# Column groups, a merged product and row groups for the sample tokens' matmuls in a hybrid decoder step

## The chip, the cores and the metric

The kernel runs on one core of a Trainium2 chip. The metric is device time in microseconds; before the change the median of three runs is 3350.75 (3350.13 to 3359.12).

## What is computed

One step of a two-layer decoder, in fp32, for 1024 prompt tokens and 64 sample tokens (8 sequences of 8 tokens, each with a state or cache of its own). Layer 0 is a gated delta rule with 8 heads, layer 1 a differential attention with 8 heads; an MLP of width 4096 follows each. Two parts of it matter here.

```python
# delta rule, per head; prompt in chunks, a sample sequence is one chunk of 8 with its own state s
u = u_c - einsum("bhcd,bhdv->bhcv", w_c, s)
o = einsum("bhcd,bhdv->bhcv", q_c, s) + einsum("bhce,bhev->bhcv", a_c, u)
s = s * e_c[..., None, None] + einsum("bhcd,bhcv->bhdv", k_c, u)

# attention, per head and for each of two maps m; a sample sequence sees 256 cached keys and its own 8
s = concatenate([einsum("bqhmd,bkhmd->bhmqk", q, k) for k in keys]) * B_HD ** -0.5
p = softmax(where(mask, s, min)); a = p[:, :, 0] - lam * p[:, :, 1]
```

## The kernel before

Five engine programs run side by side and wait for each other on counting semaphores; TensorE's (PE's) order of work is written out by hand. PSUM has 8 banks `PS[:, b, :]`. The large projections run as three single-pass products on split operands (`x_hi`, `x_lo`, `w_hi`, `w_lo`) in slabs of 128 output columns, with 3 groups of 364 or 360 tokens. Small products are plain fp32, which the trace shows as two records (and two weight loads) each.

**Delta stage.** For each head `delta_pre_tensor` and `delta_levels_tensor` prepare the chunks and invert the triangular matrices. Then `delta_window_tensor` (L996) interleaves the scan over 8 prompt chunks and the sample chunk with the projection slabs s = 1, 2, 3 of the next head, 8 steps k each: a scan step, then the slab's nine products of step k. In the last head there is no next head, so the scan stands alone.

The sample chunk has its 8 states, 128x128 each, in `SB8`, loaded by SP. In the order of PE's queue:

- `scan_sample_w` (L921) multiplies each batch's state with that batch's 8 columns of W into bank 7: batches 0 to 3 at s = 2, k = 7, batches 4 to 7 at s = 3, k = 0, behind `scan_o` of chunk 7.
- `scan_sample_u` (L929) adds the value part at s = 3, k = 1. ScalarE copies the result (L1148), PE transposes it (`scan_sample_t`, L943, at k = 2), ScalarE scales and copies it again (L1152).
- `scan_sample_q` (L934) multiplies the same states with 8 columns of decayed q into bank 3: batches 0 to 3 at k = 1, 4 to 7 at k = 2.
- `scan_sample_o` (L948, k = 3) adds the part within the chunk; ScalarE copies it to `OR` (L1159).
- GpSimd makes `u_by_batch` (L1542) from U and scales the states by their decay (L1546); `scan_sample_state` (L953, k = 6) forms the update, two products of 512 columns over 64 rows into banks 5 and 4, which VectorE adds (L1339).

`pe_norm` (L744) makes the sums of squares for the key norm (k = 2, 4, 5) and the output norm (k = 7 and twice behind the window) in banks 6 and 7; its third call waits for ScalarE's logarithm of the first (`norm_ln`, L1069). W lies over the memory of the inverse's work tile, decayed q has a tile of its own.

**Attention stage.** The body of `att_tensor` (L2282) does one head: transposes of cached keys, keys and values, the sample scores, then the prompt scores tile by tile, interleaved with the next head's projection. For the sample scores `QZ` holds, for each batch, a 128-wide block of weights that is zero but for that batch's 8 queries of both maps; 8 products accumulate into bank 4 (L2330), rows ordered by map, batch, query. One product with all queries adds the sample's own keys (L2333), one adds the mask (L2334). VectorE then takes the row maximum (L2772); the softmax follows, and `sample_combine` (L2340) joins both maps with the matrix `CM`, made from `STK` and the per-row factor `LC`. VectorE fills `QF` and `QZ` at the head's start with four copies (L2739, L2740).

Of the kernel before, what the change touches and what calls it, by code (L numbers as in the profile page):

```python
# [23 lines left out]
P = 128  # L24
# [93 lines left out]
def program(nc, x_prompt, x_sample, cache_k, cache_v, page_table, state_delta, state_conv,  # L118
# [318 lines left out]
    QD = mem.tensor("q_decayed", [P, UW])  # L437
# [6 lines left out]
    TU = mem.tensor("inverse_pair", [P, 2, U, HB])  # L444
    a_u = mem.at
# [17 lines left out]
    WT = Region(a_t).tensor("w_t", [P, U, P])  # L463
# [457 lines left out]
    def scan_sample_w(pe, h, first, last):  # L921

        if first == 0:
            pe.wait_ge(d_si, 16 * h + 16)
        for b in range(first, last):
            nc.tensor.matmul(PS[:, 7, b * NQ:(b + 1) * NQ], SB8[:, b, :], WT[:, U - 1, b * NQ:(b + 1) * NQ],
                             start=(b == 0), stop=False, skip_group_check=True)

    def scan_sample_u(pe, h):  # L929
        last = U - 1  # L930
        nc.tensor.matmul(PS[:, 7, 0:P], VB[:, last, :], UI[:, last, :], start=False, stop=True,
                         skip_group_check=True).then_inc(d_pu.sem, 1)

    def scan_sample_q(pe, h, first, last):  # L934

        if first == 0:
            pe.wait_ge(d_uc.sem, d_uc.at(h, U - 1))
        for b in range(first, last):
            nc.tensor.matmul(PS[:, 3, b * NQ:(b + 1) * NQ], SB8[:, b, :],
                             QD[:, (U - 1) * P + b * NQ:(U - 1) * P + (b + 1) * NQ],  # L940
                             start=(b == 0), stop=False, skip_group_check=True)
# [6 lines left out]
    def scan_sample_o(pe, h):  # L948
        pe.wait_ge(d_uc.sem, d_uc.at(h))
        nc.tensor.matmul(PS[:, 3, 0:NS], U8[:, :], ATT[0:NS, U - 1, 0:NS], start=False, stop=True,  # L950
                         skip_group_check=True).then_inc(d_po.sem, 1)

    def scan_sample_state(pe, h):  # L953
        last = U - 1
        pe.wait_ge(d_uz.sem, d_uz.at(h, 1))
        pe.wait_ge(d_st.sem, d_st.at(h, U - 1))
        for half in range(2):
            mm = nc.tensor.matmul(PS[:, 5 - half, :], KD[0:NS, last, :], UZ[:, 4 * half:4 * half + 4, :],
                                  start=True, stop=True)
        mm.then_inc(d_ps.sem, 1)  # L960
# [35 lines left out]
    def delta_window_tensor(pe, h, g):  # L996

        for s in range(1, 4):
            if g is not None:
                n = in_slab(g, s)  # L1000
                pe.wait_ge(w_lo.sem, w_lo.at(n.n))
            for k in range(KC):
                if s == 1 and k % 2 == 0:
                    scan_u(pe, h, k // 2)
                elif s == 1:
                    scan_o(pe, h, k // 2)
                elif s == 2 and k == 0:
                    scan_u(pe, h, 4)
                elif s == 2 and k >= 2 and k % 2 == 0:
                    scan_o(pe, h, 3 + k // 2)  # L1010
                elif s == 2 and k >= 3:
                    scan_u(pe, h, 4 + k // 2)
                elif s == 3 and k == 0:
                    scan_o(pe, h, 7)
                    scan_sample_w(pe, h, 4, NB)
                elif s == 3 and k == 1:
                    scan_sample_u(pe, h)
                    scan_sample_q(pe, h, 0, 4)
                elif s == 3 and k == 2:
                    scan_sample_t(pe, h)  # L1020
                    scan_sample_q(pe, h, 4, NB)
                elif s == 3 and k == 3:
                    scan_sample_o(pe, h)
                elif s == 3 and k == 6:
                    scan_sample_state(pe, h)
                elif s == 3 and k == 7:
                    pe_norm(pe, o_pe, o_sq, o_ln, h, 0)
                if g is not None:
                    if s == 2 and 4 <= k < 7:
                        pe_norm(pe, q_pe, q_sq, q_ln, 2 * g, k - 4)  # L1030
                    if s == 3 and k == 2:
                        pe_norm(pe, q_pe, q_sq, q_ln, 2 * g + 1, 0)
                    if s == 3 and k == 3:
                        tail_tensor(pe, h, g)
                    if s == 3 and 4 <= k < 6:
                        if k == 4:
                            pe.wait_ge(a_tc.sem, a_tc.at(g))
                        pe_norm(pe, q_pe, q_sq, q_ln, 2 * g + 1, k - 3)
                if s == 2 and k == 7:
                    if g is not None:  # L1040
                        pe.wait_ge(q_ln.sem, q_ln.at(2 * g, 2))
                    scan_sample_w(pe, h, 0, 4)
                if g is not None:
# [102 lines left out]
    def sample_u_t_scalar(act, h):  # L1146
        act.wait_ge(d_pu.sem, d_pu.at(h, U))
        nc.scalar.activation(U8T[:, :], PS[:, 7, 0:P], ACT.Copy).then_inc(d_uc.sem, 1)  # L1148
# [5 lines left out]
    def o_scalar(act, h, t):  # L1154
        act.wait_ge(d_po.sem, d_po.at(h, t + 1))
        if t == 0:
# [3 lines left out]
                             PS[:, 4 if t < U - 1 else 3, 0:w], ACT.Copy).then_inc(d_oc.sem, 1)  # L1160
# [811 lines left out]
    QZ = mem.tensor("q_by_batch", [P, NB * (P + NQ)])  # L1972
# [16 lines left out]
    MASKF = Region(ks1_at).tensor("masks_f32", [P, 4 * P + NS])  # L1989
# [44 lines left out]
    NBC = 10  # L2034
# [33 lines left out]
    def att_sync(sp):  # L2068
# [4 lines left out]
        mask = np.zeros((P, 4 * P + NS), np.float32)  # L2073
# [5 lines left out]
        q, k = (np.arange(P) % NS)[:, None], np.arange(NS)[None, :]  # L2079
        mask[:, 4 * P:] = np.where((q // NQ == k // NQ) & (k % NQ <= q % NQ), 0.0, NEG)  # L2080
        for dst, a, name in ((COS[:, :], tables[:, 0], "c_cos"), (SIN[:, :], tables[:, 1], "c_sin"),
                             (BO64[:, :], np.kron(np.eye(2), np.ones((B_HD, B_HD))), "c_map_ones"),
                             (STK[:, :], np.concatenate([np.eye(NS)] * 2), "c_stack"),
# [194 lines left out]
    def att_tensor(pe):  # L2278
# [3 lines left out]
        def body(j, a):  # L2282
# [45 lines left out]
            pe.wait_ge(b_pc.sem, b_pc.at(h))  # L2328
            for b in range(NB):
                nc.tensor.matmul(PS[:, 4, 0:PAST], QZ[:, b * P:(b + 1) * P],  # L2330
                                 KCT[:, NPG * b:NPG * (b + 1), :].rearrange("p n c -> p (n c)"),
                                 start=(b == 0), stop=(b == NB - 1))
# [325 lines left out]
    def att_vector(dve):  # L2658
        def constants():
            dve.wait_ge(b_in, 16 * 6)  # L2660
            nc.vector.memset(MIX[:, :, T:TP], 0.0).then_inc(b_ct.sem, 1)
            nc.vector.memset(QZ[:, :], 0.0).then_inc(b_ct.sem, 1)
# [6 lines left out]
            nc.vector.tensor_copy(LC[0:NS, :], ONES[0:NS, 0:1]).then_inc(b_ct.sem, 1)  # L2669
            nc.vector.tensor_copy(LC[NS:P, :], LAM[NS:P, 0:1]).then_inc(b_ct.sem, 1)  # L2670
# [58 lines left out]
        def body(j, a):  # L2729
# [6 lines left out]
            for m in range(2):  # L2736
                r = map_rows(m)
                q = Q[r, SEQ:T]
# [264 lines left out]
```

## Time and profile before

| | us |
|---|---|
| median of the runs | 3350.75 |
| profiled execution | 3356.4 |
| its span, first to last instruction | 3354.6 |
| PE busy | 3249.9 (97%) |
| VectorE, ScalarE, GpSimd busy | 1511.4, 1130.7, 686.8 |
| mean granted TensorE clock | 0.979 |

The profiled execution took 3356.4 us, 1.8 more than its span. Busy time is the union of an engine's records. A PE record's duration includes its way through the array, so neighbours overlap; what a product costs the queue is the distance from its start to the next start. The delta heads lie from about 100 to 890 us, the first MLP from there to 1780, the attention heads from 1826 to 2490, the second MLP behind them.

### The profile page before, as it was taken

To read this page: it belongs to the slowest core of one execution; us is meant where nothing else is said; L and a number is where in the kernel's file an instruction comes from. 1 tells how busy PE (TensorE), PEld (TensorE's weight loads), DVE (VectorE), ACT (ScalarE), POOL (GpSimd) and SP (SyncE) were. 2 spreads that over 40 slices of the span, in tenths; PEclk is the share of its full clock that TensorE was granted. 3 is DMA by queue.
4 is the path that set the end of the run, shared out by engine and by line. 5 is a ranking of instruction groups with operands and counts; after the bars stand their busy time and mean duration, and the time that the engine had idled before them with its cause. 6 is when DMAs were issued, how large, how long until landed. Compare 5 with 4: busy or idle time off the path is not lost. (4 is left out here: it accounts for less than half of the span.)

```text
span 3354.6 us, 56314 instructions
## 1 busy us (share of the span) xinstructions
PE 3249.9 (97%) x23761; PEld 3112.1 (93%) x23761; DVE 1511.4 (45%) x2296; ACT 1130.7 (34%) x2103; POOL 686.8 (20%) x549
## 2 busy tenths in 40 slices
PE   8999999999899999999998999999989999999998
PEld 7999999898799999999998888888789999999998
DVE  5566655665372223222244555555655222233222
ACT  4455544555313111111123454444532211111111
POOL 1223122222023112211112111111113211111210
PEclk9999999999799999999999999999989999999999
DMA  3111111101011111111113222222201111111111
GB/s 110 27 34 28 40 28 35 35 25 34 27 45 45 45 45 45 45 45 45 42 45 92 62 62 62 62 61 61 55 23 41 51 41 45 41 45 51 45 45 66
DMA packets 255520, 157.62 MB, mean 47 GB/s; under 512 B 10036, under 2 KB 251974, under 8 KB 255270
## 3 DMA queue, kind: packets, MB, share of 16 engines
q1 hardware_dynamic: 255270, 154.01, 15.9%
q8 instruction: 190, 3.11, 0.4%
q14 instruction: 60, 0.49, 0.0%
HBM read 133.33 MB, written 18.42 MB: 45 GB/s over the span
## 5 line engine op out<-in xcount | busy, mean ns | idle before, releaser
L203 PE MATMUL ps<-x_hi,w_hi 128*128 128x364 f32 (+1 forms) x2157 | 501.4, 340 | 0.6 <-DVE w_lo L193 0.6
L193 DVE TENSOR_TENSOR w_lo<-w_raw,w_hi 128x1024 fp32r<-128x1024 f32 x200 | 290.1, 1451 | 447.7 <-ACT w_hi L189 447.7
L189 ACT ACTIVATE w_hi<-w_raw 128x1024 fp32r<-128x1024 f32 x200 | 211.6, 1058 | 794.0 <-PE ps L203 582.9
L203 PE MATMUL ps<-x_lo,w_hi 128*128 128x364 f32 (+1 forms) x2157 | 474.7, 328 | 0.0
L203 PE MATMUL ps<-x_hi,w_lo 128*128 128x364 f32 (+1 forms) x2157 | 472.6, 327 | 0.0
L203 PEld LDWEIGHTS ps<-x_hi,w_hi 128*128 128x128 f32 x2157 | 369.1, 188 | 21.7 <-issue 5.3
L203 PEld LDWEIGHTS ps<-x_lo,w_hi 128*128 128x128 f32 x2157 | 372.9, 188 | 0.0
L203 PEld LDWEIGHTS ps<-x_hi,w_lo 128*128 128x128 f32 x2157 | 372.4, 188 | 0.0
L1902 DVE TENSOR_TENSOR acc<-ps,acc 128x1092 f32<-128x1092 f32 x128 | 165.6, 1294 | 437.1 <-PE ps L203 437.1
L183 POOL TENSOR_TENSOR w_raw<-w_raw,params 128x1024 f32<-128x1024 f32 x120 | 235.5, 1966 | 567.6 <-DMA w_raw<-in_w_up 267.5
L203 PE MATMUL ps<-hidden_hi,w_hi 128*128 128x364 f32 (+1 forms) x1536 | 339.2, 329 | 0.0
L203 PE MATMUL ps<-hidden_hi,w_lo 128*128 128x364 f32 (+1 forms) x1536 | 338.4, 328 | 0.0
L203 PE MATMUL ps<-hidden_lo,w_hi 128*128 128x364 f32 (+1 forms) x1536 | 338.3, 328 | 0.0
L1922 POOL TENSOR_TENSOR hidden_lo<-tmp,hidden_hi 128x1092 fp32r<-128x1092 f32 x64 | 163.0, 2546 | 794.0 <-ACT hidden_hi L1871 794.0
L203 PEld LDWEIGHTS ps<-hidden_lo,w_hi 128*128 128x128 f32 x1536 | 266.4, 189 | 0.0
L203 PEld LDWEIGHTS ps<-hidden_hi,w_hi 128*128 128x128 f32 x1536 | 266.2, 188 | 0.0
L203 PEld LDWEIGHTS ps<-hidden_hi,w_lo 128*128 128x128 f32 x1536 | 266.1, 188 | 0.0
L1869 ACT ACTIVATE tmp<-tmp 128x1092 f32<-128x1092 f32 x64 | 71.5, 1117 | 412.1 <-DVE tmp L1891 412.1
L1891 DVE SCALAR_TENSOR_TENSOR tmp<-ps,rstd 128x1092 f32<-128x1092 f32 x64 | 82.9, 1296 | 238.3 <-PE ps L203 230.2
L2159 PE MATMUL ps<-x_hi,w_hi 128*128 128x364 f32 (+1 forms) x504 | 175.6, 348 | 0.7 <-DVE mix L2675 0.7
L2159 PE MATMUL ps<-x_hi,w_lo 128*128 128x364 f32 (+1 forms) x504 | 165.1, 328 | 0.0
L2159 PE MATMUL ps<-x_lo,w_hi 128*128 128x364 f32 (+1 forms) x504 | 165.0, 327 | 0.0
(379 smaller groups left out, 5329.5 us busy)
## 6 DMA issues: line engine op xcount, KB each, us to landing
w_raw<-in_w_up SPq DMA_DIRECT2D x64, 512.0 KB, 3.9
w_raw<-in_w_down SPq DMA_DIRECT2D x64, 512.0 KB, 3.4
w_raw<-in_w_in_a SPq DMA_DIRECT2D x32, 512.0 KB, 4.1
w_raw<-in_w_kv SPq DMA_DIRECT2D x16, 512.0 KB, 3.7
cache_pages<-in_cache_k SPq DMA_DIRECT2D x128, 64.0 KB, 1.9
cache_pages<-in_cache_v SPq DMA_DIRECT2D x128, 64.0 KB, 1.9
x_in<-in_x_prompt SPq DMA_DIRECT2D x8, 512.0 KB, 5.5
state_sample<-in_state_delta SPq DMA_DIRECT2D x8, 512.0 KB, 4.1
```

The lines of the kernel that those rows point to most:

```text
L183: nc.gpsimd.tensor_tensor(RAW[s.slot][:, :, :], RAW[s.slot][:, :, :], gain(g).unsqueeze(2).to_broadcast([P, KC, P]), ALU.mult).then_inc(w_ ...
L189: nc.scalar.activation(WH[s.slot][:, :, :], RAW[s.slot][:, :, :], ACT.Copy).then_inc(w_hi.sem, 1)
L193: nc.vector.tensor_tensor(WL[s.slot][:, :, :], RAW[s.slot][:, :, :], WH[s.slot][:, :, :].bitcast(F32), ALU.subtract).then_inc(w_lo.sem, 1)
L203: mm = nc.tensor.matmul(PS[:, bank + g, 0:WIDTH[g]], wt, x[:, k, g * GRP:g * GRP + WIDTH[g]], start=(k == 0 and t == 0), stop=(k == chunks ...
L1869: nc.scalar.activation(t, t, ACT.Square).then_inc(self.hid.sem, 1)
L1891: nc.vector.scalar_tensor_tensor(grouped(TMP[up][:, :]), banks(3 * op), 0.0, grouped(RSTD[:, :]), ALU.max, ALU.mult).then_inc(self.free.se ...
L1902: nc.vector.tensor_tensor(grouped(ACC[:, m, :]), banks(3 * ((op + a) % 2)), grouped(ACC[:, m, :]), ALU.add).then_inc(self.free.sem, 1)
L1922: nc.gpsimd.tensor_tensor(HID[par][1][:, s, :], TMP[up][:, :], HID[par][0][:, s, :].bitcast(F32), ALU.subtract).then_inc(self.lo.sem, 1)
L2159: mm = nc.tensor.matmul(PS[:, bank, 0:WIDTH[g]], w[s.slot][:, k, :], x[:, k, g * GRP:g * GRP + WIDTH[g]], start=(k == 0 and t == 0), stop= ...
```

## The change

The sample scores use weight blocks of 32 columns: batch b writes partitions 32 (b mod 4) to 32 (b mod 4) + 31 of bank 4, where batches b and b + 4 accumulate into the same 32 rows with their 16 queries in different halves. The rows' order changes with it, and the mask, `STK` and `LC` follow.

In the delta window one product per batch multiplies the state with W's and q's 8 columns at once (a moving operand of 2 x 8 columns, for which both now lie in one tile), into columns 0 to 127 and 128 to 255 of bank 3. Batches 0 to 3 come at s = 3, k = 0 behind `scan_o`, batches 4 to 7 at k = 1 ahead of `scan_sample_u`. The update's two products each take only the 32 rows that belong to their four batches.

```diff
-    QD = mem.tensor("q_decayed", [P, UW])
+    mem.at = a_t + 2 * UW * 4
-    WT = Region(a_t).tensor("w_t", [P, U, P])
+    WQ = Region(a_t).tensor("w_t_and_q_decayed", [P, 2, UW])
+    WT = WQ[:, 0, :].rearrange("p (u c) -> p u c", u=U)
+    QD = WQ[:, 1, :]
...
-    def scan_sample_w(pe, h, first, last):
+    def scan_sample_wq(pe, h, first, last):
         if first == 0:
             pe.wait_ge(d_si, 16 * h + 16)
+            pe.wait_ge(d_uc.sem, d_uc.at(h, U - 1))
+        sums = PS[:, 3, 0:2 * P].rearrange("p (a c) -> p a c", a=2)
         for b in range(first, last):
-            nc.tensor.matmul(PS[:, 7, b * NQ:(b + 1) * NQ], SB8[:, b, :], WT[:, U - 1, b * NQ:(b + 1) * NQ],
+            c = (U - 1) * P + b * NQ
+            nc.tensor.matmul(sums[:, :, b * NQ:(b + 1) * NQ], SB8[:, b, :], WQ[:, :, c:c + NQ],
                              start=(b == 0), stop=False, skip_group_check=True)
...
-        nc.tensor.matmul(PS[:, 7, 0:P], VB[:, last, :], UI[:, last, :], start=False, stop=True,
+        nc.tensor.matmul(PS[:, 3, 0:P], VB[:, last, :], UI[:, last, :], start=False, stop=True,
...
-    def scan_sample_q(pe, h, first, last):
...
-        nc.tensor.matmul(PS[:, 3, 0:NS], U8[:, :], ATT[0:NS, U - 1, 0:NS], start=False, stop=True,
+        nc.tensor.matmul(PS[:, 3, P:P + NS], U8[:, :], ATT[0:NS, U - 1, 0:NS], start=False, stop=True,
...
-            mm = nc.tensor.matmul(PS[:, 5 - half, :], KD[0:NS, last, :], UZ[:, 4 * half:4 * half + 4, :],
+            r = slice(half * NS // 2, (half + 1) * NS // 2)
+            mm = nc.tensor.matmul(PS[:, 5 - half, :], KD[r, last, :], UZ[r, 4 * half:4 * half + 4, :],
                                   start=True, stop=True)
...
                 elif s == 3 and k == 0:
                     scan_o(pe, h, 7)
-                    scan_sample_w(pe, h, 4, NB)
+                    scan_sample_wq(pe, h, 0, 4)
                 elif s == 3 and k == 1:
+                    scan_sample_wq(pe, h, 4, NB)
                     scan_sample_u(pe, h)
-                    scan_sample_q(pe, h, 0, 4)
                 elif s == 3 and k == 2:
                     scan_sample_t(pe, h)
-                    scan_sample_q(pe, h, 4, NB)
...
-                if s == 2 and k == 7:
-                    if g is not None:
-                        pe.wait_ge(q_ln.sem, q_ln.at(2 * g, 2))
-                    scan_sample_w(pe, h, 0, 4)
...
-    QZ = mem.tensor("q_by_batch", [P, NB * (P + NQ)])
+    QZ = mem.tensor("q_by_batch", [P, 2, P + 2 * NQ])
...
-    NBC = 10
+    NBC = 9
...
+        row = np.arange(P)
+        second = row % (2 * NQ) // NQ
+        token = (4 * (row % 32 // (2 * NQ)) + row // 32) * NQ + row % NQ
...
-                             (STK[:, :], np.concatenate([np.eye(NS)] * 2), "c_stack"),
+                             (STK[:, :], np.eye(NS)[token], "c_stack"),
...
+            queries = QZ[:, :, :].rearrange("p a c -> p (a c)")
             for b in range(NB):
-                nc.tensor.matmul(PS[:, 4, 0:PAST], QZ[:, b * P:(b + 1) * P],
+                rows = slice(32 * (b % 4), 32 * (b % 4) + 32)
+                nc.tensor.matmul(PS[rows, 4, 0:PAST], queries[:, 32 * b:32 * b + 32],
                                  KCT[:, NPG * b:NPG * (b + 1), :].rearrange("p n c -> p (n c)"),
-                                 start=(b == 0), stop=(b == NB - 1))
+                                 start=(b < 4), stop=(b >= 4))
...
-            nc.vector.tensor_copy(LC[0:NS, :], ONES[0:NS, 0:1]).then_inc(b_ct.sem, 1)
-            nc.vector.tensor_copy(LC[NS:P, :], LAM[NS:P, 0:1]).then_inc(b_ct.sem, 1)
+            nc.vector.scalar_tensor_tensor(LC[:, :], MASKF[:, 4 * P + NS:4 * P + NS + 1], LAM[:, 0:1],
+                                           MASKF[:, 4 * P + NS + 1:4 * P + NS + 2], ALU.mult, ALU.add).then_inc(b_ct.sem, 1)
...
-                nc.vector.tensor_copy(QF[r, m * NS:(m + 1) * NS], q)
+                nc.vector.tensor_copy(
+                    QF[r, :].rearrange("p (b a c) -> p a b c", b=4, a=2)[:, :, :, m * NQ:(m + 1) * NQ], q)
                 ins = nc.vector.tensor_copy(
-                    QZ[r, :].rearrange("p (b c) -> p b c", b=NB)[:, :, m * NS:m * NS + NQ],
-                    q.rearrange("p (b q) -> p b q", b=NB))
+                    QZ[r, :, 0:P].rearrange("p a (b c) -> p a b c", b=4)[:, :, :, m * NQ:(m + 1) * NQ], q)
```

ScalarE's copies of U and of the sample output (L1148, L1159) read the new places in bank 3. The mask's constant grows by the two columns that `LC` is made from.

## Rows read from the trace of the kernel before

**Rows 1.** Busy time of each engine by stage: PE, PEld, DVE, ACT, POOL, clock, DMA.
```profile
180.20:282.00 101.80, 99.84 (x1090) 92.52 (x1089) 63.48 (x119) 50.86 (x103) 26.83 (x30) 1.00 0.12 33
870.30:907.90 37.60, 29.66 (x97) 23.61 (x98) 12.39 (x14) 18.27 (x25) 3.74 (x2) 0.50 0.11 31
2074.40:2157.60 83.20, 81.44 (x553) 72.89 (x553) 46.52 (x102) 41.17 (x110) 15.10 (x20) 0.96 0.23 62
2119.60:2126.40 6.80, 6.40 (x22) 4.68 (x23) 3.87 (x4) 3.67 (x10) 2.39 (x2) 0.50 0.37 104
```

**Rows 2.** PE's groups by line and form: busy us, mean ns | idle before.
```profile
L2330 PE MATMUL ps<-cache_keys_t,q_by_batch 128*128 128x256 f32 x128 | 29.1, 380 | 0.4 <-DVE q_by_batch L2740 0.4
L958 PE MATMUL ps<-u_by_batch,k_decayed 64*128 64x512 f32 x32 | 17.6, 675 | 0.3 <-POOL u_by_batch L1542 0.3
L926 PE MATMUL ps<-w_t,state_sample 128*128 128x8 f32 x128 | 16.8, 258 | 0.0
```

**Rows 3.** PE's timeline, sample scores of attention head 3: start, us, what.
```profile
2074.45 3.62 PE L2330 MATMUL ps<-cache_keys_t,q_by_batch 128*128 128x256 f32 x16
2077.91 0.33 PE L2333 MATMUL ps<-k_odd,q_all_batches 128*128 128x64 f32 x2
```

**Rows 4.** PE's timeline in the same head, into and out of row groups.
```profile
2088.04 0.33 PE L2159 MATMUL ps<-x_lo,w_hi 128*128 128x364 f32 x1
2088.21 0.33 PE L2159 MATMUL ps<-x_hi,w_lo 128*128 128x364 f32 x1
2088.47 0.70 PE L2192 MATMUL ps<-k_odd,q_odd 64*128 64x256 f32 x4
2089.00 0.39 PE L2195 MATMUL ps<-k_odd,q_odd 64*128 64x128 f32 x4
...
2089.43 0.43 PE L2159 MATMUL ps<-x_hi,w_hi 128*128 128x360 f32 x1
2089.70 0.32 PE L2159 MATMUL ps<-x_lo,w_hi 128*128 128x360 f32 x1
```

**Rows 5.** VectorE's timeline behind the sample scores; in brackets its idle time.
```profile
2078.30 0.49 DVE L2772 TENSOR_REDUCE softmax_scalars<-ps 128x1 f32<-128x320 f32 x1 [2.23 <-PE ps L2334]
```

**Rows 6.** PE's timeline in delta head 0, s = 3, k = 1 and 2.
```profile
185.65 0.38 PE L931 MATMUL ps<-inverse_t,v_scaled 128*128 128x128 f32 x2
185.87 0.96 PE L939 MATMUL ps<-q_decayed,state_sample 128*128 128x8 f32 x8
186.68 0.75 PE L203 MATMUL ps<-x_hi,w_hi 128*128 128x364 f32 x3
...
188.25 0.27 PE L946 MATMUL ps<-ident,u_sample_t 128*128 128x128 f32 x1
...
189.17 0.86 PE L752 MATMUL ps<-squares,ones 128*128 128x364 f32 x2
```

**Rows 7.** ScalarE's timeline in the same window.
```profile
186.24 1.11 ACT L1067 ACTIVATE squares<-k_t 128x1092 f32<-128x1092 f32 x1
...
202.53 1.28 ACT L355 ACT_TABLE_LOAD   x1
203.82 0.47 ACT L1071 ACTIVATE head_rstd<-ps 128x364 f32<-128x364 f32 x1
```

**Rows 8.** PE's timeline at the end of that window.
```profile
197.98 1.98 PE L958 MATMUL ps<-u_by_batch,k_decayed 64*128 64x512 f32 x4
...
203.60 0.77 PE L752 MATMUL ps<-squares,ones 128*128 128x364 f32 x2
204.35 0.57 PE L752 MATMUL ps<-squares,ones 128*128 128x364 f32 x1
```

**Rows 9.** Timeline of PE and ScalarE in the last delta head.
```profile
886.07 0.36 ACT L1152 ACTIVATE u_sample<-ps,head_scalars 64x128 f32<-64x128 f32 x1 [1.54 <-PE ps L946]
887.47 0.69 PE L950 MATMUL ps<-attn_t,u_sample 64*128 64x64 f32 x2
888.46 3.78 PE L958 MATMUL ps<-u_by_batch,k_decayed 64*128 64x512 f32 x4 [0.30 <-POOL u_by_batch L1542]
```

More of the change, by code:

```diff
@@ L930, in scan_sample_u @@
         last = U - 1
-        nc.tensor.matmul(PS[:, 7, 0:P], VB[:, last, :], UI[:, last, :], start=False, stop=True,
+        nc.tensor.matmul(PS[:, 3, 0:P], VB[:, last, :], UI[:, last, :], start=False, stop=True,
                          skip_group_check=True).then_inc(d_pu.sem, 1)
-    def scan_sample_q(pe, h, first, last):
[L936 to L941, printed above, removed]
     def scan_sample_t(pe, h):
@@ L1147, in sample_u_t_scalar @@
         act.wait_ge(d_pu.sem, d_pu.at(h, U))
-        nc.scalar.activation(U8T[:, :], PS[:, 7, 0:P], ACT.Copy).then_inc(d_uc.sem, 1)
+        nc.scalar.activation(U8T[:, :], PS[:, 3, 0:P], ACT.Copy).then_inc(d_uc.sem, 1)
     def sample_u_scalar(act, h):
@@ L1159, in o_scalar @@
         nc.scalar.activation(OR[:, t * P:t * P + w],
-                             PS[:, 4 if t < U - 1 else 3, 0:w], ACT.Copy).then_inc(d_oc.sem, 1)
+                             PS[:, 4, 0:w] if t < U - 1 else PS[:, 3, P:P + w], ACT.Copy).then_inc(d_oc.sem, 1)
     def delta_first_window_scalar(act):
@@ L1988, in program @@
     PGT = Region(cw_at).tensor("page_numbers", [1, NB * NPG], I32)
-    MASKF = Region(ks1_at).tensor("masks_f32", [P, 4 * P + NS])
+    MASKF = Region(ks1_at).tensor("masks_f32", [P, 4 * P + NS + 2])
     KCT = Region(probs1_at).tensor("cache_keys_t", [P, NB * NPG, P])
@@ L2072, in att_sync @@
         tables = rope_tables()
-        mask = np.zeros((P, 4 * P + NS), np.float32)
+        mask = np.zeros((P, 4 * P + NS + 2), np.float32)
         q, k = np.arange(P)[:, None], np.arange(P)[None, :]
@@ L2078, in att_sync @@
                 mask[:, (2 * n + part) * P:(2 * n + part + 1) * P] = np.concatenate([rows, rows])
-        q, k = (np.arange(P) % NS)[:, None], np.arange(NS)[None, :]
-        mask[:, 4 * P:] = np.where((q // NQ == k // NQ) & (k % NQ <= q % NQ), 0.0, NEG)
+        row = np.arange(P)
+        second = row % (2 * NQ) // NQ
+        token = (4 * (row % 32 // (2 * NQ)) + row // 32) * NQ + row % NQ
+        q, k = token[:, None], np.arange(NS)[None, :]
+        mask[:, 4 * P:4 * P + NS] = np.where((q // NQ == k // NQ) & (k % NQ <= q % NQ), 0.0, NEG)
+        mask[:, 4 * P + NS], mask[:, 4 * P + NS + 1] = second, 1 - second
         for dst, a, name in ((COS[:, :], tables[:, 0], "c_cos"), (SIN[:, :], tables[:, 1], "c_sin"),
                              (BO64[:, :], np.kron(np.eye(2), np.ones((B_HD, B_HD))), "c_map_ones"),
-                             (STK[:, :], np.concatenate([np.eye(NS)] * 2), "c_stack"),
+                             (STK[:, :], np.eye(NS)[token], "c_stack"),
                              (MASKF[:, :], mask, "c_masks")):
@@ L2661, in constants @@
             nc.vector.memset(MIX[:, :, T:TP], 0.0).then_inc(b_ct.sem, 1)
-            nc.vector.memset(QZ[:, :], 0.0).then_inc(b_ct.sem, 1)
+            nc.vector.memset(QZ[:, :, :], 0.0).then_inc(b_ct.sem, 1)
             nc.vector.memset(QF[:, :], 0.0).then_inc(b_ct.sem, 1)
@@ L2737, in body @@
                 r = map_rows(m)
-                q = Q[r, SEQ:T]
-                nc.vector.tensor_copy(QF[r, m * NS:(m + 1) * NS], q)
+                q = Q[r, SEQ:T].rearrange("p (a b q) -> p a b q", a=2, b=4)
+                nc.vector.tensor_copy(
+                    QF[r, :].rearrange("p (b a c) -> p a b c", b=4, a=2)[:, :, :, m * NQ:(m + 1) * NQ], q)
                 ins = nc.vector.tensor_copy(
-                    QZ[r, :].rearrange("p (b c) -> p b c", b=NB)[:, :, m * NS:m * NS + NQ],
-                    q.rearrange("p (b q) -> p b q", b=NB))
+                    QZ[r, :, 0:P].rearrange("p a (b c) -> p a b c", b=4)[:, :, :, m * NQ:(m + 1) * NQ], q)
             ins.then_inc(b_qz.sem, 1)
```

## The prediction

> **What bounds the kernel now.** I read the busy time by stage first. In one delta head TensorE (PE) is busy 99.84 of 101.80 us, in one attention head 81.44 of 83.20 [rows 1]; no other engine comes near. So a product taken off PE's queue is worth its time on that queue, unless PE then meets something that it used to arrive behind. Two stretches differ: the last delta head, where the granted clock is 0.50 (1.2 of 2.4 GHz) and PE is busy 29.66 of 37.60 us, and the attention stretches in which the clock falls, one of which is the fourth of [rows 1].
>
> Next the groups by form, for what the change touches [rows 2]. All are fp32, and each such product shows as two records. The means (380, 675 and 258 ns) overlap, so I price by distances between starts in the timeline.
>
> **Part 1, attention's sample scores.** Eight products of 256 columns, 16 records, run from 2074.45 to 2077.91: 3.46 us, 0.216 a record [rows 3]. The weights are 128 wide and mostly zeros. After the change there are again 16 records of 256 columns, but each fills 32 of the array's 128 columns, and four groups write different partitions of the same bank. If the four groups run side by side, the stretch is 16/4 x 0.216 = 0.86 us.
>
> No row of before has column groups that share all rows. The nearest are products in two row groups [rows 4]: four records of 64x256 take 2088.47 to 2089.00, 0.53 us, where one after another they would take 4 x 0.216 = 0.86. So two groups do run side by side. The same rows price a switch of shape: the step into the pair is 0.26 where records stand 0.17 apart, the first four records take 0.10 more than 0.43, and on the way back the first record takes 0.27 in place of 0.17. That is 0.2 going in, and I take 0.2 coming out. From both sides the new stretch is thus 0.86 (four groups, no switch) to 3.46 + 0.4 = 3.86 (no overlap, two switches). I take 0.86 + 0.4 = 1.26, as the row-group rows are nearest. Saving: 2.2 us a head, 17.6 in eight.
>
> The Trainium skill (TensorE: Matmul & The Clock Gate, Part 3) gives a measured 2.38 times for three column tiles. By that figure scaled to four, an estimate, the stretch would be about 1.1 + 0.4 us and the saving 15.7; no run here shows it.
>
> What waits behind the scores is VectorE's maximum, which stands idle 2.23 us for them [rows 5]; it moves forward with them, and the products of the next key slab cover the softmax as before. The four small copies that build the queries remain four; VectorE makes them well ahead of the scores except in head 0, where PE waits 0.4 us for them once [rows 2]. The smaller memset, one copy less for the combining scalars and the wider mask table are one-time work ahead of head 0, with VectorE waiting behind them: nothing.
>
> **Part 2, delta's sample products.** Before, W takes 8 products of 8 columns and q another 8, in groups of four. One group of 8 records lasts from 185.87 to 186.68, 0.81 us, 0.10 a record [rows 6], and the restart behind it costs 0.08 more (0.75 for the next three records, which end in 0.66 elsewhere). The 128-column product ahead of it also steps 0.11 a record (185.65 to 185.87), so the step is the weights' and not the columns'. Sixteen columns in place of 8 should be free; the upper bound is 0.11, the step at 128 columns, or 0.2 us a head. Two groups fewer remove 1.7 us a head from PE's queue.
>
> The order changes too. W's first four move from in front of the chunk-7 output to behind it, and the second four behind nine slab products; the U product thus has 0.89 us less ahead of it and 0.89 more, and starts where it did (185.65). The wait that the new function takes is the one that the chunk-7 output already took. The state's landing is waited for later than before. ScalarE's copy of U reads another bank, at the same moment. GpSimd's two products on U and on the state, and the store behind them, can only start earlier; PE waits for them at the update alone. Behind it the transpose (188.25) moves to about 187.4 and the key-norm sum (189.17) to about 187.5, each past one q group less or two. Its input is ScalarE's square, which ends at 186.24 + 1.11 = 187.35 [rows 7], a cover of only 0.1 us. That is late next; if it holds, the 1.7 us stays to the end of the window, for ScalarE there waits for PE.
>
> **Part 3, the state update.** Its four records of 512 columns occupy 1.98 us, some 0.43 each [rows 8]. In two row groups, by [rows 4], the two products overlap and 0.86 us goes. I cost this at nothing in heads 0 to 6. Behind it ScalarE runs a chain of its own: the table load at 202.53, then the first logarithm of the output norm, from 203.82 to 204.29 [rows 7]. PE's second sum starts at 203.60 and occupies 0.6, and its third, which waits for that logarithm, starts at 204.35 [rows 8]. PE already waits there a little over 0.1 us; what the update gives back turns into a wait of about 1 us at this place. Bounds: 0 to 0.86 a head.
>
> In the last delta head nothing covers the chain. The sample output starts at 887.47, though its input was ready at 886.07 + 0.36 = 886.43: q's second group stood ahead [rows 9]. That gives 1.0 us. The update there takes 3.78 us at 1.2 GHz, of which up to 1.7 goes; ScalarE's chain leaves about 1. Together 2.
>
> **Sum.** 17.6 + 7 x 1.7 + 2.0 = 31.5 us. The profiled execution took 3356.4 us (its span 3354.6), so it would take 3324.9. The median of the runs shown is 3350.75, 5.65 below that execution; I set the forecast against the median: 3319.
>
> **Rivals.**
>
> *Two column groups at a time.* If the first records of a group start only behind both records of the group before, 16 records take 9 steps: 9 x 0.216 + 0.4 = 2.34, a saving of 1.1 a head, 9 in all, and the time is 3328. Against it: in row groups four records of 256 columns took 0.53, where this order would give 3 x 0.216 + 0.1 = 0.75 [rows 4]. For it: there the rows differ, here they are shared. The Trainium skill (TensorE: Matmul & The Clock Gate, Part 3) says that products start and end in the order of the program and that a weight load overlaps a running product only where the row groups differ; by that rule it would come out so, and the trace disagrees for row groups. Chance 0.15.
>
> *The column groups don't overlap*, so that the change doesn't do what it says: 3.86 against 3.46, 0.4 lost a head, 3.2 in all. Delta's 13.9 remain, 10.7 net: 3340. Nothing in the trace excludes it. Chance 0.18.
>
> *ScalarE takes delta's gain back.* The cover of 0.1 us [rows 6, 7] fails, and the key-norm sum waits as long as the q groups did. 17.6 + 2.0 remain: 3331. Against it: the square is done by a chain that starts ahead of the change's place and doesn't move. Chance 0.08.
>
> *The clock, on the other side.* In the fourth row of [rows 1] PE is busy 6.40 of 6.80 us and still has 1.2 GHz. If thinner work (32 columns of the array, a wait of 1 us more in delta) lets the clock fall for 6.8 us more in each of 15 heads, each loses 3.4: 51 - 31.5 = 19.5 us slower, 3370. It decides from a loss of 41.5 us, 5.5 us more at the low level in each head. Against it: the new stretches are a microsecond long, and delta's head stood at 1.00 [rows 1]. For it: head lengths shift, so where the falls come may change either way. Chance 0.05.
>
> **How the numbers follow.** The forecast case, four groups side by side, has 0.54. A change of about 0.3% (10 us) is what a measurement of this kernel tells from none. The forecast, the two groups and ScalarE's case are all faster (0.77); of the case without overlap, at 10.7 us, I count 0.07 as faster and 0.11 as the same; the clock is slower, 0.05. Faster 0.84, same 0.11, slower 0.05. The forecast's own range is 3313 to 3327: below, by up to 6 us of the update that PE keeps; above, by 8 x 0.2 for columns and some falls of the clock. The range of all cases, 3311 to 3342, takes in the case without overlap and leaves out the clock and the far ends, some 0.15.
>
> **What would show it.** Right: the score stretch starts the sum over all batches' own keys about 1.3 us behind its first record, its 16 records merged in time; PE records fall by 128; the q line is gone and the merged line's 8 records still take 0.8 us; the update occupies about 1.1 us; the third output-norm sum waits near 1 us for ScalarE's logarithm. Wrong: a score stretch of 2.3 or 3.9 us, a wait for the square ahead of the key-norm sum, a granted clock in the attention heads well below 0.96.

## The result and the profile after

The changed kernel takes 3333.79 us (median of five runs, 3329.78 to 3339.19), against 3355.4 for five runs of the kernel before beside them. The ratio is 0.9941, 95% interval 0.9928 to 0.9954: faster by 20 us, 15 to 24. The forecast was 3319, a gain of 31.5; the time lies in the whole range (3311 to 3342) and above the range of the forecast case (3313 to 3327). The profiled execution took 3333.79 us, with a span of 3331.7, 22.9 below the span before.

The page of the changed kernel, its span and the first line of busy times:

```profile
span 3331.7 us, 56058 instructions
PE 3218.6 (97%) x23633; PEld 3079.7 (92%) x23633; DVE 1509.9 (45%) x2295; ACT 1130.0 (34%) x2103; POOL 693.0 (21%) x549
```

PE's busy time fell by 31.3 us (from 3249.9), near the sum of the prediction, but the span fell by only 22.9. Busy time counts work at the low clock at its longer time, so that this agreement is in part chance. PE's records fell by 128 (from 23761), as forecast. So first: did each part do what it should?

**Scores.** PE's timeline of the changed kernel at attention head 3, and its group by form:

```profile
2055.65 0.49 PE L2240 MATMUL ps<-o_tile_squared,ones 128*128 128x128 f32 x2
2056.07 1.07 PE L2328 MATMUL ps<-cache_keys_t,q_by_batch 128*32 128x256 f32 x16
2057.07 0.43 PE L2331 MATMUL ps<-k_odd,q_all_batches 128*128 128x64 f32 x2
```

```profile
L2328 PE MATMUL ps<-cache_keys_t,q_by_batch 128*32 128x256 f32 x128 | 8.6, 385 | 0.4 <-DVE q_by_batch L2739 0.4
```

From the first record to the next product it is 1.00 us, against 3.46 [rows 3]; a record takes as long as before (385 ns, 380 in [rows 2]), but four run at once: the busy time of the group is 8.6 us in place of 29.1. VectorE's maximum starts at 2057.57 right behind other work of its own; the 2.23 us that it stood idle [rows 5] are gone.

**Delta's merged product and update.** PE's timeline in delta head 0 (start, us), then ScalarE's, and the groups by form:

```profile
179.97 0.96 PE L931 MATMUL ps<-w_t_and_q_decayed,state_sample 128*128 128x16 f32 x8
180.79 0.41 PE L964 MATMUL ps<-x_hi,w_hi 128*128 128x364 f32 x1
...
182.37 0.96 PE L931 MATMUL ps<-w_t_and_q_decayed,state_sample 128*128 128x16 f32 x8
183.18 0.47 PE L936 MATMUL ps<-inverse_t,v_scaled 128*128 128x128 f32 x2
...
184.98 0.27 PE L942 MATMUL ps<-ident,u_sample_t 128*128 128x128 f32 x1
185.09 0.82 PE L754 MATMUL ps<-squares,ones 128*128 128x364 f32 x2
...
193.85 1.13 PE L955 MATMUL ps<-u_by_batch,k_decayed 32*128 32x512 f32 x4
...
198.61 0.77 PE L754 MATMUL ps<-squares,ones 128*128 128x364 f32 x2
200.22 0.88 PE L754 MATMUL ps<-squares,ones 128*128 128x364 f32 x2 [0.83 <-ACT head_rstd L1063]
```

```profile
183.86 1.11 ACT L1059 ACTIVATE squares<-k_t 128x1092 f32<-128x1092 f32 x1
...
199.69 0.84 ACT L1063 ACTIVATE head_rstd<-ps 128x364 f32<-128x364 f32 x2
```

```profile
L754 PE MATMUL ps<-squares,ones 128*128 128x364 f32 x144 | 58.4, 491 | 5.9 <-ACT head_rstd L1063 5.8
L931 PE MATMUL ps<-w_t_and_q_decayed,state_sample 128*128 128x16 f32 x128 | 16.9, 266 | 0.0
L955 PE MATMUL ps<-u_by_batch,k_decayed 32*128 32x512 f32 x32 | 10.0, 701 | 1.3 <-POOL u_by_batch L1534 1.3
```

Eight records with 16 columns step into the next product after 0.82 us (179.97 to 180.79), as with 8 columns [rows 6]: the second 8 columns are free. The key-norm sum starts at 185.09, its square ends at 183.86 + 1.11 = 184.97: the cover of 0.1 us held. The update occupies 1.13 us in place of 1.98 [rows 8], and its saving stands again as a wait of the third output-norm sum: 0.83 us of idle time here, 5.8 in seven heads, where before no such wait shows in the group's row. All of this is as forecast.

**Where the span went.** Busy time by stage, first of the changed kernel, then of the kernel before (length, then PE, PEld, DVE, ACT and POOL busy, granted clock, DMA share, GB/s). The stages are: start and delta heads 0 to 6; the last delta head; output projection and first MLP; attention heads 0 to 6; the last attention head; the rest.

```profile
0.00:804.40 804.40, 770.10 (x7998) 718.08 (x7999) 490.61 (x956) 403.35 (x805) 201.22 (x219) 0.99 0.15 41
804.40:890.70 86.30, 61.79 (x770) 51.95 (x769) 29.51 (x66) 36.00 (x86) 18.05 (x26) 0.77 0.08 20
890.70:1813.90 923.20, 913.16 (x5458) 908.25 (x5458) 333.35 (x258) 202.92 (x204) 197.28 (x86) 0.99 0.16 47
1813.90:2382.10 568.20, 554.13 (x3861) 493.54 (x3862) 325.45 (x713) 287.41 (x763) 103.96 (x130) 0.96 0.24 63
2382.10:2444.40 62.30, 43.41 (x291) 34.90 (x290) 29.97 (x81) 29.74 (x87) 8.29 (x16) 0.84 0.14 39
2444.40:3331.70 887.30, 875.97 (x5262) 873.01 (x5262) 300.98 (x224) 170.63 (x163) 164.21 (x72) 0.99 0.15 47
```

```profile
0.00:819.40 819.40, 790.88 (x8111) 736.00 (x8112) 491.40 (x956) 404.07 (x805) 197.99 (x219) 0.99 0.14 41
819.40:901.80 82.40, 62.79 (x786) 53.58 (x784) 29.55 (x66) 35.89 (x86) 18.08 (x26) 0.79 0.08 21
901.80:1826.80 925.00, 914.18 (x5459) 909.27 (x5459) 334.10 (x259) 203.04 (x205) 196.12 (x86) 0.99 0.16 47
1826.80:2405.00 578.20, 563.92 (x3857) 506.96 (x3858) 325.44 (x713) 287.19 (x762) 102.26 (x130) 0.97 0.23 62
2405.00:2466.40 61.40, 43.48 (x292) 35.09 (x290) 29.93 (x81) 29.87 (x87) 8.27 (x16) 0.84 0.14 40
2466.40:3354.60 888.20, 874.69 (x5262) 871.19 (x5262) 300.96 (x224) 170.59 (x163) 164.14 (x72) 0.99 0.15 47
```

The first stage gives 15.0 us: seven delta heads at 1.8 (12.6), and 2.3 ahead of them that are not the change's (the first 100.6 us at a granted clock of 0.98, where before they were 103.0 at 0.95). Seven attention heads give 10.0, where 8 x 2.2 was forecast, 15.4 for these seven. The last delta head is 3.9 us *longer* (forecast 2.0 shorter), at a granted clock of 0.77 for 0.79; the last attention head 0.9 longer (forecast 2.2 shorter), at 0.84 in both. The stages that the change doesn't touch give 1.8 and 0.9. What is missing lies in the stages whose clock is low, and there it counts what the low stretch falls on. In the last attention head the scores did give their time (from them to `combine`'s product 3.66 us, where before it was 6.01), and it went again further on; the largest part shows at the sample values, first in the changed kernel, then before:

```profile
2405.43 5.48 PE L2227 MATMUL ps<-sample_probs_t,cache_pages 128*128 128x8 f32 x32 [0.41 <-issue]
```

```profile
2429.21 3.71 PE L2231 MATMUL ps<-sample_probs_t,cache_pages 128*128 128x8 f32 x32 [0.41 <-issue]
```

The same 32 records take 5.48 us, most of it at 1.2 GHz, in place of 3.71.

### The profile page after: what moved, and what is told of

Its sections match the earlier page's. It is cut to its first block and busy times, and to the rows that moved or that the text cites. A ratio compares the mean times of both kernels' runs of the same rounds, so it can differ in the third digit from the quotient of the medians.

```text
span 3331.7 us, 56058 instructions
## 1 busy us (share of the span) xinstructions
PE 3218.6 (97%) x23633; PEld 3079.7 (92%) x23633; DVE 1509.9 (45%) x2295; ACT 1130.0 (34%) x2103; POOL 693.0 (21%) x549
```

## The experiments

**Theory A:** each part saves what its own stretch shows, and what is missing is time at 1.2 GHz. **Rival B:** the removed work comes back as waits. For the clock I use a number that every run has: its span times (1 - mean granted clock), the time that it would have given back at 2.4 GHz throughout if PE never waited; "work" is the rest, span times clock, PE's waits included. It counts time at the low level, not what that time cost. The clock has three digits, so a single run's number is good to 1.7 us; the table has means over the runs. Each ratio goes by the runs of the kernel before that were taken beside it.

| kernel | runs | median us | ratio to before, 95% | work | lost to the clock |
|---|---|---|---|---|---|
| before | 33 | 3356.0 | 1 | 3281.8 | 72.3 |
| changed | 5 | 3333.8 | 0.9941 (0.9928 to 0.9954) | 3254.1 | 78.0 |
| e1, attention alone | 6 | 3339.7 | 0.9957 (0.9944 to 0.9970) | 3264.4 | 74.0 |
| e2, delta alone | 8 | 3345.3 | 0.9968 (0.9956 to 0.9979) | 3270.3 | 72.7 |
| e3, full update | 5 | 3332.0 | 0.9926 (0.9913 to 0.9939) | 3253.3 | 75.9 |
| e4, other order | 6 | 3334.5 | 0.9935 (0.9920 to 0.9950) | 3251.1 | 80.5 |
| e5, third sum's bank | 5 | 3326.2 | 0.9909 (0.9893 to 0.9924) | 3248.8 | 73.8 |
| e6, q products later | 6 | 3333.3 | 0.9935 (0.9922 to 0.9947) | 3259.3 | 71.6 |
| e7, sample values split | 6 | 3337.2 | 0.9946 (0.9933 to 0.9960) | 3269.2 | 65.6 |
| e8, before with e7's split | 6 | 3371.9 | 1.0051 (1.0037 to 1.0064) | 3298.0 | 73.0 |
| e9, e5 with full update | 5 | 3327.0 | 0.9911 (0.9898 to 0.9925) | 3251.4 | 75.2 |
| e10, scores padded | 5 | 3341.5 | 0.9950 (0.9936 to 0.9963) | 3268.9 | 70.1 |
| e11, e5 with a later sum | 4 | 3327.7 | 0.9909 (0.9894 to 0.9924) | 3246.2 | 78.1 |

The changed kernel has 27.7 us less work, and loses 5.7 us more to the clock. With a spread from run to run of about 5 us in both, the uncertainty of this difference (one standard error) is 2.5 for its five runs. Six kernels have the changed attention heads, e4 with another order inside the score stretch (changed, e1, e3, e4, e5, e9: 32 runs); together they lose 76.3, 4.0 more than the 72.3 of before, with an uncertainty of 1.3. So the loss did grow, by some 4 to 6 us in these means; single runs overlap, and the six kernels' means lie anywhere from 73.8 to 80.5.

**e1 and e2: each half alone.** e1 has the diff's lines of the attention stage, e2 those of the delta stage.

> Only attention's sample scores in four column groups; delta as before. Theory A (each part saves what its own stretch shows, and what is missing is time at the 1.2 GHz level): the score stretch takes 1.0 us in place of 3.46 in all eight heads, 2.4 x 8 = 19 us less work, of which some 7 us are given back as more time at the low level in the attention heads; net 10 to 13 us below the kernel before, delta's heads unchanged. Rival B (the missing time is waits in delta, and attention's gain came through whole): 17 to 19 us below.

> Only the merged product and the update's row groups in delta; attention as before. Theory A: heads 0 to 6 are 1.75 us shorter each, 12 in all; the last delta head is 2 us shorter in work but its time at the low level may grow, so between -2 and +5; net 7 to 14 us below the kernel before, and the attention heads keep their 34 us at the low level. Rival B (part of delta's gain comes back behind the window as waits): under 7 us below, with PE's wait in each head over 1 us longer than the third sum's.

e1 has 17.4 us less work and a time of 14 us less (10 to 19; the medians are 16 apart); e2 11.5 less work and 11 us (7 to 15). For e1 the interval takes in both expectations, so it decides nothing; e2 is as A expected. Windows of e2 (last delta head, then attention heads 0 to 6):

```profile
806.70:887.40 80.70, 57.46 (x770) 48.12 (x768) 29.47 (x66) 36.01 (x86) 18.02 (x26) 0.80 0.08 22
1811.90:2390.60 578.70, 564.54 (x3858) 507.33 (x3859) 326.15 (x713) 287.88 (x762) 102.67 (x130) 0.97 0.23 62
```

With the delta edit alone the last head takes 80.70 us at a clock of 0.80, 1.7 less than before. The changed kernel has the same instructions there and takes 86.30: the difference lies ahead of the head's first merged product, 61.7 us in e2 at a clock of 0.90, 67.5 in the changed kernel at 0.82; behind it the two take 19.0 and 18.8. So the same instructions met other falls of the clock. Two of them in the changed kernel:

```profile
840.30:847.10 6.80, 6.09 (x31) 5.55 (x30) 0.96 (x3) 3.47 (x10) 0.00 (x0) 0.50 0.28 80
854.00:884.70 30.70, 24.18 (x81) 17.58 (x80) 4.23 (x8) 9.83 (x19) 3.74 (x2) 0.50 0.05 13
```

That the edit plays no part in where they come isn't shown. Of the ten traces with the merged product e2's has the shortest last delta head; in the other nine it takes 83.4 to 88.9 us, and in the three with delta's old products 81.7 (e1), 82.4 and 84.7 (e8). In e2 the attention heads have their old length and clock. What the edit does in the last delta head shows in ScalarE's timeline of e2:

```profile
873.34 0.36 ACT L1144 ACTIVATE u_sample<-ps,head_scalars 64x128 f32<-64x128 f32 x1 [0.56 <-PE ps L942]
874.47 0.22 ACT L1151 ACTIVATE mix<-ps 128x64 f32<-128x64 f32 x1 [0.77 <-PE ps L946]
...
884.85 2.12 ACT L1688 ACTIVATE mix_hi<-mix 128x1092 fp32r<-128x1092 f32 x2 [1.42 <-DVE mix L1452]
```

From the copy of U to the copy of the sample output it is 1.13 us; before it was 888.20 - 886.07 = 2.13 (the first start is in [rows 9]). That is the 1.0 us forecast for q's second group. From there to the first `mix_hi` it is 10.38 us in place of 11.05: 0.67 for the update, where 1.0 was forecast. Both stretches are at 1.2 GHz throughout.

**e3: the update over 64 rows again.**

```diff
-            r = slice(half * NS // 2, (half + 1) * NS // 2)
+            r = slice(0, NS)
```

> The changed kernel with the update's two products over all 64 rows again. Theory A (the update's 0.86 us turned wholly into PE's wait for the first logarithm): heads 0 to 6 keep their length within 0.1 us each, the third output-norm sum waits about 0.15 us in place of 1.0; the last delta head is some 0.9 to 1.7 us longer; the whole within 2 us of the changed kernel. Rival (the row groups were worth their 0.86 us a head): 6 to 8 us slower than the changed kernel.

A head of this kernel without a fall of the clock takes 100.0 us, as in the changed kernel, and the wait is gone from the group's row:

```profile
304.20:404.20 100.00, 98.02 (x1073) 90.67 (x1072) 63.54 (x119) 50.77 (x104) 27.96 (x30) 1.00 0.13 34
...
L754 PE MATMUL ps<-squares,ones 128*128 128x364 f32 x144 | 57.7, 487 | 0.1
```

Its median is 1.8 us below the changed kernel's, with overlapping intervals. The last delta head takes 88.9 at a clock of 0.71 in the trace; its part from ScalarE's copy of U (L1140) to the output projection, which holds the update, takes 15.9 us where the changed kernel's takes 14.7, 1.2 longer, as expected. The update's row groups were worth nothing in heads 0 to 6, as the prediction had it.

**e4: the same products in another order.**

```diff
-            for b in range(NB):
+            for b in (0, 4, 1, 5, 2, 6, 3, 7):
```

> The same eight score products in another order: batches 0, 4, 1, 5, 2, 6, 3, 7, so that the four records of one column group stand together in the queue. Theory A (each column group takes its own records as they come, however they stand in the queue): the stretch stays at about 1.0 us and the time is that of the changed kernel. Rival (the queue reaches only as far as the first record of the next products ahead of the running ones): a group's first record starts behind the third or fourth record of the group before, 13 steps of 0.216 us, 2.8 us and the switches, 1.8 us longer in each of eight heads, 15 us slower.

```profile
2059.24 1.09 PE L2328 MATMUL ps<-cache_keys_t,q_by_batch 128*32 128x256 f32 x16
2060.26 0.43 PE L2331 MATMUL ps<-k_odd,q_all_batches 128*128 128x64 f32 x2
```

The stretch is 1.02 us, the time that of the changed kernel. The order in the queue doesn't matter; the rival is out.

**e5 and e9: is the update's saving there, behind the wait?** e5 puts the third output-norm sum into bank 5, which is free once VectorE has added the update; e9 is e5 with e3's edit.

```diff
-        pe_norm(pe, o_pe, o_sq, o_ln, h, 2)
+        pe.wait_ge(d_st.sem, d_st.at(h))
+        pe_norm(pe, o_pe, o_sq, o_ln, h, 2, 5)
```

> The changed kernel with the third output-norm sum in bank 5 in place of bank 6, so that it waits for the state's additions and no longer for ScalarE's first logarithm. Theory A (the update's saving stands in heads 0 to 6 as PE's wait of 1.0 us at this sum, and nothing behind it needs that time): the wait goes, heads 0 to 6 are 0.8 to 1.0 us shorter each, 6 to 7 us in all. Rival (the chain of ScalarE and VectorE behind it sets the next head's start anyway): PE waits as long at a later place, and the time is that of the changed kernel within 2 us.

> The third output-norm sum in bank 5, as in e5, and the update's two products over all 64 rows again. Theory A (the row groups save PE 0.86 us a head, which the changed kernel could not use and e5 can): 0.8 us a head more than e5 in heads 0 to 6 and about 0.9 us in the last, 5 to 7 us slower than e5, within 2 us of the changed kernel. Rival (the row groups save nothing on the queue): the time of e5.

One delta head at clock 1.00 in e5, and in e9:

```profile
301.90:400.90 99.00, 97.03 (x1074) 90.48 (x1074) 63.58 (x120) 50.67 (x104) 27.93 (x30) 1.00 0.13 35
```

```profile
304.20:404.10 99.90, 97.92 (x1075) 90.88 (x1074) 63.64 (x119) 50.88 (x104) 27.88 (x30) 1.00 0.13 35
```

In e5 a head takes 99.0 us, 1.0 less than in the changed kernel, and the whole is 7.6 us faster (medians; the intervals of the two ratios don't meet). With the full update it is 99.9 again. So the row groups do save 0.9 us a head on PE's queue, but only a kernel without that wait can use it. That is shown by the heads, not by the whole time. There e9 was expected 5 to 7 us behind e5 and within 2 of the changed kernel; it is 0.8 behind e5 (3327.0 against 3326.2; means 4.1 apart) and 6.8 ahead of the changed kernel, though its heads are as long as that one's. Runs that spread over 9 to 14 us can hide the 0.9 us of each head; what e9 gains in the whole stays open. e5 has the lowest median here; e9 and e11 are not told from it.

**e6, e7, e8: can the order of work buy the clock back?** Where the clock falls in an attention head, it does so some 40 to 50 us behind the scores: at the sample values (32 records of 8 columns) or right behind them, in a stretch of 16 us without projection products (from 2092.3 to 2108.4 us in head 3). e6 moves 12 products of the next head's q slab from the tile before to directly ahead of them, e7 puts the 12 between two halves of the values, e8 does the same to the kernel before. The edit of e7, cut:

```diff
-            unit_products(q, 5, 2, range(4, KC)).then_inc(w_used.sem, 1)
             values(pe, h, 2)
...
-            values(pe, h, SAMPLE_AT)
+            values(pe, h, SAMPLE_AT, 0)
+            unit_products(q, 5, 2, range(4, KC)).then_inc(w_used.sem, 1)
+            values(pe, h, SAMPLE_AT, 1)
```

> The changed kernel with half of the next head's last q group (12 products of 360 columns, 2 us) moved from in front of the sixth tile's scores to directly ahead of the sample values. Nothing is added or left out. Theory A (what the attention heads lack is time at 1.2 GHz, and it comes from the stretch of 16 us around the sample values that holds no projection products): the mean time lost to the clock, span times (1 - granted clock) over the runs, falls from 78 us towards 70, and the kernel is 4 to 12 us faster than the changed kernel. Rival (the clock falls wherever it falls, whatever the order): 78 us stay, and the time is the same or, by a wait for the later copy of the q group, slower.

> The changed kernel with the same 12 products put between the two halves of the sample values' 32 records, so that no stretch of 8-column products is longer than 1.9 us. Theory A: as for the moved products but more, lost time from 78 us towards 60 to 65, 8 to 18 us faster than the changed kernel. Rival: 78 us stay, the time is the same or slower.

> The kernel before the change with the same split of its sample values. Theory A (the clock's price hangs on the order of work in the attention heads and not on the column groups): its lost time falls from 73 us to about that of the split changed kernel, and the two then differ by the work alone, 27 us. Rival (only the changed kernel has lost anything to the clock): its time stays at that of the kernel before, within 3 us.

The loss falls as A expected in e6 and e7, to 71.6 and 65.6, but the time doesn't: the work rises by 5 and 15 us. One attention head of e6 without a fall, and for comparison one of e3, also without:

```profile
2061.60:2141.10 79.50, 76.35 (x553) 68.36 (x552) 46.66 (x102) 41.16 (x111) 16.36 (x20) 1.00 0.24 64
```

```profile
1898.50:1977.00 78.50, 76.01 (x552) 68.15 (x551) 46.47 (x102) 40.99 (x110) 16.92 (x20) 1.00 0.25 65
```

A head of e6 is 1.0 us longer at the same clock, with PE idle for 3.15 us of it in place of 2.49. The list of PE's waits says for what: output sums that wait for GpSimd's squares, 22.2 us in all of e6 where the changed kernel has 17.4. Where the moved products had stood, they had covered that wait. For e8 neither expectation holds: the split costs the kernel before 16 us, and its loss stays at 73. A cheaper order at the same waits wasn't found, so what the clock takes is not shown to be recoverable.

**e10: the column groups' thin work, or the length of the head?**

```diff
-            for b in range(NB):
+            for n, b in enumerate([0, 1, 2, 3] * 5 + list(range(NB))):
```

> The changed kernel with 20 more score products (batches 0 to 3 five times over, whose sums the real ones overwrite) ahead of the real eight, 40 records in four column groups, so that an attention head gets back its old length: 10 x 0.216 = 2.16 us a head, 17.3 us in all. Theory A (the changed heads lose more to the clock because of their length, that is of where each one's stretch around the sample values comes to lie, and not because of the column groups): at the same time at the low level a head takes 2.2 us more than the changed kernel's, and the lost time falls from 78 us to the 72 of the kernel before: 9 to 14 us slower than the changed kernel. Rival B (products of 32 columns lower the clock, and this has 3.5 times as many): lost time of 80 us or more, over 18 us slower than the changed kernel.

PE's timeline at head 3, and two heads of this kernel at clocks 0.96 and 0.98:

```profile
2066.09 3.23 PE L2328 MATMUL ps<-cache_keys_t,q_by_batch 128*32 128x256 f32 x56
2069.25 0.43 PE L2331 MATMUL ps<-k_odd,q_all_batches 128*128 128x64 f32 x2
```

```profile
1899.70:1982.70 83.00, 81.24 (x592) 71.59 (x591) 46.50 (x102) 41.06 (x110) 15.02 (x20) 0.96 0.23 62
2066.10:2147.80 81.70, 79.71 (x593) 70.64 (x593) 46.59 (x102) 40.96 (x111) 15.09 (x20) 0.98 0.24 64
```

(The 20 more products are 40 more records, 56 with the real 16.) The stretch takes 3.16 us, 0.056 a record. The heads are as long as before the change, and the loss is 70.1 us, no more than before; the time is 7.7 us above the changed kernel's, below A's range of 9 to 14. B is out: with 3.5 times as much work in 32 columns the clock isn't lower. How A's part of it comes about the trace doesn't show: in it, the slowest of the five runs, six of the seven attention heads stand at 0.96, where before three did.

**e11: one more wait filled.**

```diff
-            out_sum(pe, h, 6)
             pe.wait_ge(b_ev.sem, b_ev.at(h + 1, 8))
-            unit_products(v, 7, 2, range(0, 6))
+            unit_products(v, 7, 2, range(0, 2))
+            out_sum(pe, h, 6)
+            unit_products(v, 7, 2, range(2, 6))
```

> e5 with one more wait filled: the seventh tile's output sum in attention, for which PE stands 1.1 us in each of seven heads right behind the tile's values, is moved behind the first six products of the next head's last v group. Theory A (a wait on PE is worth its length wherever ready products can stand in it): 0.9 to 1.1 us a head, 6 to 8 us faster than e5, about 3319. Rival (the products then wait for the copy of the v group before, or the eighth tile's values for the later sum): the time of e5 or slower.

PE's waits in e5, and in e11 (line waited for: us in total, times, longest):

```profile
PE ps L2241 <- POOL o_tile_squared L2856: 16.0, 21, 2.9
```

```profile
PE ps L2156 <- DVE mix L2675: 9.7, 10, 1.3
...
PE ps L2241 <- POOL o_tile_squared L2857: 7.8, 13, 2.9
```

The rival holds. 8.2 us of waiting for the squares went, and 9.7 us of waiting for VectorE's copy of the v group before came in their place: two waits that end nearly together (for the squares 1.15 us behind the seventh tile's values in e5, for the copy 1.29 behind them in e11), of which a list shows mainly the one that PE meets first. Time as e5.

## Why the prediction was right, and where it was short

**The scores** came out as priced: 1.00 us from the first record on, and 0.1 more going in (the record ahead of it starts 0.20 us earlier, where its like are 0.11 apart [rows 6]), 1.1 for a forecast of 1.26. At an equal clock a whole head confirms it. Rows of the changed kernel:

```profile
1813.90:1893.50 79.60, 77.55 (x553) 69.34 (x554) 45.65 (x101) 40.57 (x109) 12.87 (x18) 0.98 0.25 67
1973.60:2056.10 82.50, 80.72 (x556) 71.82 (x556) 46.56 (x102) 41.15 (x111) 15.13 (x20) 0.94 0.23 62
2056.10:2137.00 80.90, 79.06 (x556) 70.07 (x557) 46.42 (x102) 41.10 (x111) 16.15 (x20) 0.96 0.24 63
```

At 0.96 a head takes 80.90 us where it took 83.20 [rows 1], 2.3 less. The rival of two groups at a time, which would have given 2.34 us for the stretch, and that of no overlap (3.86) are out, by this trace and by e4. By the Trainium skill (TensorE: Matmul & The Clock Gate, Part 3) products start and end in program order; the trace differs. Of the single records four start within 20 ns (0, 7, 14 and 20) and the next four 0.24 us later. Records don't name their group, but two of one group can hardly be among the four, as a record takes 0.216 us; so they are the four groups' first, and the second record of the first group, which stands ahead of the other three in the queue, starts 0.24 us behind its first. The Trainium skill's measured 2.38 times for three column tiles (TensorE: Matmul & The Clock Gate, Part 3) has its counterpart here in 3.46 / 1.00 for four, with the switches.

**The merged product** gave 1.8 us a head for 1.7, and 1.0 in the last head as forecast. ScalarE's case is out: the square was in time.

**The update** gave nothing in heads 0 to 6, for the reason named, and e5 against e9 shows its 0.9 us a head. In the last head it gave 0.67 for 1.0 against before, and 1.2 against the full update in the same order (e3).

**The step that failed** is the clock's place in the sum. The prediction let a fall of the clock into the range of its own case ("some falls of the clock") and into a rival of 3370, and left it at nothing in the sum. Over the runs the loss grew by 5.7 us: 27.7 us of work gained (of 31.5 forecast) and some 6 given back. In time it may be more. By their stretches the parts gave 8 x 2.3 + 7 x 1.8 + 1.7 = 32.7 us, more than forecast, and the medians of 33 and 5 runs are 22.2 apart. In the pair of profiles seven attention heads fall 6 us short of 7 x 2.3, the last delta head 5.6 short of its 1.7, and the last attention head 3 short of its 2.3: 15 us, of which 5 come back in stretches that the change doesn't touch. Five of seven attention heads stand at 0.96 or 0.94, where [rows 1] and the other six before had 0.96 or 0.98, and the last delta head ran more of its work ahead of the first merged product at the low clock. The rival of the clock named the right thing at seven times its price (41.5 us for 5.7). Of the two causes that it gave, thinner work is out for the column groups (e10), and for delta's wait e3 and e9, which haven't got it, speak against it with losses of 75.9 and 75.2; head lengths that shift are left, and not shown.

Of the 14.8 us between 3319 and 3333.8, 5.7 are that loss, 3.8 are the work that the sum had in excess, and the other 5.3 are the reference. The forecast was set against the median of three runs, 3350.75; the 33 later runs have 3356.0, and the profiled execution's 3356.4, against which the sum would have given 3324.9, was the better witness. That the time lies in the whole range is luck in part: above 3327 that range was made for cases that didn't come (two groups at a time, the square late, no overlap).

What stays open: why the changed heads lose more. That the falls hang on where a head comes to lie, and not on what is in it, fits e10 (old length, old loss), and fits that the same instructions in the seven heads of one execution have a clock anywhere from 0.94 to 0.98. But e1 and e5, whose score stretches are as short, lost 74.0 and 73.8, hardly more than before, e8 at a greater length 73.0, and no run moves a head without changing it. The 2.4 us that e2 lacks of its 13.9, in work, are within what three digits of clock and eight runs can tell only in part; they were not followed further.

## What to carry to other kernels

Small products whose weights are mostly zeros (16 useful columns of 128 here) cost 0.216 us a record; put into four column groups that write different partitions, they ran four at a time whatever their order in the queue. Before counting a saving on the busiest engine, look at what it waits for next: the update's 0.9 us a head needed one more change, another bank for a sum, before they showed in the length of a head. And where a stage runs near a fall of the clock, compare heads at an equal granted clock, and leave some of the gain to the clock in the sum.

## What was not expected of the hardware

- PE took up records of other column groups far ahead in the queue: in e4 the first record of the fourth group (again told by its start) stands thirteenth and starts 40 ns behind the first, with twelve unfinished records ahead of it.
- Time at the low clock cost less than half its length in the short attention heads. The rows go 78.50, 79.60, 80.90, 82.50 us at 1.00, 0.98, 0.96, 0.94, about 1.3 us for each step; each step is 2 x 0.02 x 80 = 3.2 us more at the low level. PE waits for part of such a stretch anyway (busy 6.40 of 6.80 us in [rows 1]), which may be some of the reason. Ahead of the merged product in the last delta head it was about half: 5.8 us for 12 us more at the low level (e2 and the changed kernel).
- Delta heads of 100.0 us show a fall in about every second head (101.2 with it, at the same code), in the changed kernel as in e9; in e5, with heads of 99.0, heads 1 to 6 had none. But the pattern isn't the code's alone: with the same delta code, the kernel before had falls in four of its first seven heads and e1 in one.
